# Attention heads taken in pairs on different halves of the array, and the last two experts loaded in 2 MB transfers, in a decoder layer with 32 experts

**Profiler page.** How to read it: one execution, slowest core, us unless ns; L and a number is a source line. 1 busy time by engine, 2 the same in 40 slices (tenths; PEclk the granted TensorE clock), 3 DMA queues, 4 the chain that set the end, 5 groups by cost and what they waited for, 6 DMA issues and landing times.

```text
span 1278.5 us, 15244 instructions
## 1 busy us (share of the span) xinstructions
PE 1204.3 (94%) x6204; PEld 609.9 (48%) x6204; DVE 409.0 (32%) x817; ACT 244.3 (19%) x482; POOL 5.6 (0%) x25
## 2 busy tenths in 40 slices
PE   6999999999999999999999889989999998999897
PEld 5889877877953433333333333333333333333332
DVE  7742555546522221122222112212222221122123
ACT  6543445523510100000010000000001000000002
POOL 1000000000000000000000000000000000000000
PEclk9999999999999999999999999999999999999999
DMA  9645422134899999999999999999999999999994
GB/s 325 235 115 183 147 91 108 67 132 161 329 412 410 428 428 432 431 423 437 428 430 433 432 430 432 432 433 429 432 433 430 432 431 430 435 428 431 434 424 188
DMA packets 45004, 450.75 MB, mean 353 GB/s; under 512 B 10085, under 2 KB 11397, under 8 KB 30501
## 3 DMA queue, kind: packets, MB, share of 16 engines
q1 hardware_dynamic: 44932, 449.71, 84.6%
HBM read 448.64 MB, written 1.05 MB: 352 GB/s over the span
## 4 chain that ended last, share of the span: by engine, by line
PE 64%; DMA 32%; DVE 2%; issue 1%; ACT 1%; SPq 0%; DVEq 0%
DMA ring<-in_w_gate_up 23%; PE ps L1972 22%; PE ps L2012 10%; DMA extra<-in_w_gate_up 7%; PE ps L1539 5%; PE ps L1541 4%; PE ps L1540 4%; PE ps L1633 3%; PE ps L1924 3%; PE ps L1887 3%; DMA ring<-in_w_in 1%; PE ps L1800 1%; PE ps L1764 1%; PE ps L1994 1%; PE ps L1775 1%
## 5 line engine op out<-in xcount | busy, mean ns | idle before, releaser
L1378 DVE TENSOR_TENSOR xs<-ps,xs 128x1024 f32<-128x1024 f32 x64 | 78.2, 1224 | 539.8 <-PE ps L1924 539.8
L1972 PE MATMUL ps<-ring,mT 128*64 128x512 f32 x768 | 180.0, 606 | 20.0 <-DMA ring<-in_w_gate_up 20.0
L1972 PE MATMUL ps<-ring,hT 128*64 128x512 f32 x768 | 176.1, 597 | 13.1 <-DMA ring<-in_w_gate_up 13.0
L2012 PE MATMUL ps<-ring,early 128*64 128x512 f32 x768 | 170.1, 595 | 0.0
L914 ACT ACTIVATE early<-ps 128x512 f32<-128x512 f32 x32 | 19.1, 597 | 590.5 <-PE ps L1994 590.4
L1972 PEld LDWEIGHTS ps<-ring,mT 128*64 128x64 f32 x768 | 54.1, 138 | 134.9 <-issue 126.6
L1972 PEld LDWEIGHTS ps<-ring,hT 128*64 128x64 f32 x768 | 52.9, 136 | 123.4 <-issue 112.6
L2012 PEld LDWEIGHTS ps<-ring,early 128*64 128x64 f32 x768 | 53.1, 137 | 99.9 <-issue 99.9
L1539 PE MATMUL ps<-hT_high,ring_high 128*128 128x256 f32 x288 | 86.2, 299 | 1.2 <-PE ps L1541 0.9
L1540 PE MATMUL ps<-hT_low,ring_high 128*128 128x256 f32 x288 | 82.0, 285 | 0.0
L1541 PE MATMUL ps<-hT_high,ring_low 128*128 128x256 f32 x288 | 81.9, 284 | 0.0
(11 more groups left out here) (307 smaller groups left out, 1310.7 us busy)
## 6 DMA issues: line engine op xcount, KB each, us to landing
ring<-in_w_gate_up SPq DMA_DIRECT2D x41, 4096.0 KB, 30.2
ring<-in_w_down SPq DMA_DIRECT2D x20, 4096.0 KB, 29.7
extra<-in_w_gate_up SPq DMA_DIRECT2D x13, 4096.0 KB, 28.7
ring<-in_w_gate_up SPq DMA_DIRECT2D x14, 2048.0 KB, 12.0
extra<-in_w_down SPq DMA_DIRECT2D x7, 4096.0 KB, 29.8
ring<-in_w_in SPq DMA_DIRECT2D x11, 2048.0 KB, 8.9
ring<-in_w_down SPq DMA_DIRECT2D x7, 2048.0 KB, 14.5
extra<-in_w_gate_up SPq DMA_DIRECT2D x5, 2048.0 KB, 11.4
```

The source lines that it names most:

```text
L1378: v.tensor_tensor(xs[:, b, :], ps[:, bank:bank + 2, :].rearrange("p h n -> p (h n)"), xs[:, b, :], ALU.add).then_inc(signal, 1)
L1972: i = mm(ps[half, k, :], x_of[:, c, :], every_other(block, h), start=c == 0, stop=c == KC - 1)
L2012: i = mm(ps[half, 5, :], lhs, w[:, 1024 * r + 512 * h:1024 * r + 512 * h + 512], start=s == 0 and r == 0, stop=s == 1 and r == 3)
```

**Timings so far.**

| what | value |
|---|---|
| time, median of 3 | 1279.97 us (1279.69 to 1280.81) |
| the profiled execution, its time and its span | 1280.17 us, 1278.5 us |
| busy over the span: PE, PEld, DVE, ACT | 1204.3, 609.9, 409.0, 244.3 us |
| 200 to 250 us: PE, DVE, ACT, loads | 49.70, 27.25, 26.20 us, 85 GB/s |
| 360 to 390 us: PE, DMA share | 30.00 us, 0.98 |
| 520 to 1200 us: PE, DMA share, loads | 635.15 us, 1.00, 431 GB/s |
| granted clock, 150 to 480 us | 1.00 |
| scores of one sparse unit, from its first matmul (217.76) to the filler behind it (219.00) | 1.24 us |
| weight load (PEld), mean: values L1800 and L1801, scores L1762 and L1764 | 134, 137, 184, 184 ns |
| landing of the 4 MB loads of gate and up, median | 30.2 us |

**Task.**

```python
h = rms_norm(x, g_mix[l])
parts = jnp.split(h @ w_in[l], IN_OFFSETS, axis=-1)
...
gates = jax.nn.sigmoid((merge_l + b_merge[l]).astype(jnp.float32))
g_nsa, g_fox, g_mem_br = jnp.split(gates, N_MIXERS, axis=-1)
merged = (g_nsa * (o_nsa @ w_branch_nsa[l])
          + g_fox * (o_fox @ w_branch_fox[l])
          + g_mem_br * (o_mem @ w_branch_mem[l]))
x = x + merged @ w_out[l]
x = x + moe_ffn(rms_norm(x, g_ffn[l]), ...)
...
# one expert of moe_ffn
gu = xt @ w_gate_up[e] + b_gate_up[e]
g = jnp.minimum(gu[:, 0::2], SWIGLU_LIMIT)
u = jnp.clip(gu[:, 1::2], -SWIGLU_LIMIT, SWIGLU_LIMIT)
act = (u + 1.0) * g * jax.nn.sigmoid(SWIGLU_ALPHA * g)
return act @ w_down[e] + b_down[e]
```

**Patch.** The units go in an order by pairs in which both belong to different groups of keys (row halves of the array in the scores) and have heads of different parity (column halves in the value products). All engines step by pairs: the scores, transposes and values of both units stand together, with two fillers between. The matmuls of a pair alternate. The last two experts, not only the last, are fetched in single blocks; the loops over the experts end one earlier, and a bias product of the first eight experts stands at other items.

```diff
         def closes(q, j):
-            return isinstance(q, int) and 2 * GE * q + j == NE - 1
+            return isinstance(q, int) and 2 * GE * q + j >= NE - 2
...
-        units = ([("slc" if br == 0 else "win", h) for h in range(NH) for br in range(2)]
+        units = ([(kind, h) for two in ((0, 5), (1, 4), (2, 7), (3, 6)) for kind in ("slc", "win") for h in two]
                  + [("mem", h) for h in range(MH)] + [("fox", h) for h in range(FH)])
...
@@ block.sync, last_blocks
-                for s in range(4):
-                    sp.wait_ge(ring_used, freed + first + s)
-                    half_load(NE - 1, s, s)
-                for s in range(2):
-                    sp.wait_ge(ring_used, freed + first + 4 + s)
-                    half_load(NE - 2, KC // 2 + s, 4 + s)
+                for e in (NE - 2, NE - 1):
+                    first = BLOCKS * e - 2
+                    for s in range(4):
+                        sp.wait_ge(ring_used, freed + first + s)
+                        half_load(e, s, (first + s) % SLOTS)
+                    for s in range(2):
+                        sp.wait_ge(ring_used, freed + first + 4 + s)
+                        half_load(e - 1, KC // 2 + s, (first + 4 + s) % SLOTS)
...
@@ ScalarE
+            for p in range(UPAIRS + 1):
+                gated = p < UPAIRS and tiles_of(p)[0] < MT
+                if p >= 2:
+                    copy_heads(p - 2)
+                if gated:
+                    gate_tanh(tiles_of(p)[0])
+                if p >= 1:
+                    for u in (2 * p - 2, 2 * p - 1):
+                        copy_transposed(u)
+                if p < UPAIRS:
+                    for u in (2 * p, 2 * p + 1):
+                        exponentials(u)
+                if gated:
+                    gate_tanh(tiles_of(p)[1])
...
@@ VectorE
+            for p in range(UPAIRS):
+                tiles = tiles_of(p)
+                merging = tiles[0] < MT
+                for u in (2 * p, 2 * p + 1):
+                    maxima(u)
+                if p and tiles_of(p - 1)[0] >= MT:
+                    branch_of_tile(tiles_of(p - 1)[3])
+                if merging:
+                    if tiles[0] + 2 < MT:
+                        low_of_merge(tiles[0] + 2)
+                    gate_of_tile(tiles[0])
+                else:
+                    branch_of_tile(tiles[0])
+                    branch_of_tile(tiles[1])
+                for u in (2 * p, 2 * p + 1):
+                    normalised(u)
...
@@ TensorE, scores of a pair (memory heads stay one after the other)
-                mm(bank[:, 0:P], q[:, 0:P], k[:, 0:P], start=True, stop=False)
-                mm(bank[:, 0:P], identb[:], causal[:], start=False, stop=True)
-                mm(bank[:, P:3 * P], q[:, P:T], k[:, :], start=True, stop=False)
-                mm(bank[:, 2 * P:3 * P], identb[:], causal[:], start=False, stop=True).then_inc(score_done, 1)
+                for u in pair:
+                    mm(ps[:, u % 2, 0:P], q[u][:, 0:P], k[u][:, 0:P], start=True, stop=False)
+                for u in pair:
+                    mm(ps[:, u % 2, 0:P], identb[:], causal[:], start=False, stop=True)
+                for u in pair:
+                    mm(ps[:, u % 2, P:3 * P], q[u][:, P:T], k[u][:, :], start=True, stop=False)
+                for u in pair:
+                    mm(ps[:, u % 2, 2 * P:3 * P], identb[:], causal[:], start=False, stop=True).then_inc(score_done, 1)
...
@@ TensorE, values of a pair
+                if kind == "slc":
+                    for u in pair:
...
+                        mm(bank[u][out_rows[u], 0:T], vcmp[quarter, h // REP, :], pcT[quarter, h // 4, :],
+                           start=True, stop=False)
+                for u in pair:
+                    mm(bank[u][out_rows[u], 0:T], v0[u], probT[:, u % 2, 0:T], start=kind in ("fox", "mem"), stop=False)
+                for u in pair:
...
+                        i = mm(bank[u][out_rows[u], P:T], v1[u], probT[:, u % 2, T:T + P], start=False,
+                               stop=kind != "slc")
...
-            for s in range(len(units) + 1):
-                if s < len(units):
-                    scores(s)
-                    filler()
-                if s >= 1:
-                    transposed(s - 1)
-                if s < len(units):
-                    filler()
-                if s >= 1:
-                    values(s - 1)
+            for p in range(UPAIRS + 1):
+                if p < UPAIRS:
+                    scores(p)
+                    filler()
+                    filler()
+                if p >= 1:
+                    for u in (2 * p - 2, 2 * p - 1):
+                        transposed(u)
+                if p < UPAIRS:
+                    filler()
+                    filler()
+                if p >= 1:
+                    values(p - 1)
```

More of the change, by code:

```diff
@@ L450, in hybrid_layer, with tiles_of, heads_of_unit @@
         BRANCH = {nsa0: ("b_nsa", 0, 0), mem0: ("b_mem", 2, 8), fox0: ("b_fox", 1, 4)}
-        def tiles_ending(s):
-            last = 2 * (MT - PRE) // 2
-            return [PRE + s] if s < last else [nsa0 + 2 * (s - last) + k for k in range(2)] if s < len(units) else []
+        def tiles_of(p):
+            last = (MT - PRE) // 2
+            return [PRE + 2 * p, PRE + 2 * p + 1] if p < last else [nsa0 + 4 * (p - last) + k for k in range(4)]
         def nsa_gate(kind, h):
             return glg[:, :, 3 * h + {"cmp": 0, "slc": 1, "win": 2}[kind]]
-        closing = {u: (u // 4 if k in ("slc", "win") else 4 + h // 2 if k == "fox" else 8 + h)
-                   for u, (k, h) in enumerate(units)
-                   if (k == "win" and h % 2) or (k == "fox" and h % 2) or k == "mem"}
+        def heads_of_unit(u):
+            kind, h = units[u]
+            return 8 + h if kind == "mem" else 4 + h // 2 if kind == "fox" else h // 2
+        closing = {max(w for w in range(len(units)) if heads_of_unit(w) == heads_of_unit(u)): heads_of_unit(u)
+                   for u in range(len(units))}
+        opening_unit = {min(w for w in range(len(units)) if heads_of_unit(w) == j): j for j in closing.values()}
         closed = {}
@@ L466, in hybrid_layer @@
             closed[u] = len(closed)
+        bank_of_heads = {closing[u]: closed[u] for u in closed}
         @block.sync
@@ L603, in _ @@
                     first_down(j, s)
-            for j in range(GE, 2 * GE - 1):
+            for j in range(GE, 2 * GE - 2):
                 item(0, 0, j)
             with sp.Fori(1, PAIRS) as q:
-                for j in range(-1, 2 * GE - 1):
+                for j in range(-2, 2 * GE - 2):
                     item(0, q, j)
@@ L613, in _ @@
                 with sp.Fori(1, LEVELS) as level:
-                    for j in range(2 * GE - 1):
+                    for j in range(2 * GE - 2):
                         item(level, 0, j)
                     with sp.Fori(1, PAIRS) as q:
-                        for j in range(-1, 2 * GE - 1):
+                        for j in range(-2, 2 * GE - 2):
                             item(level, q, j)
@@ L810, in _, with exponentials, copy_transposed, copy_heads @@
             a.activation(pcT[:], ps[:, 2, :].rearrange("p (q t) -> p q t", q=2), ACT.Copy).then_inc(pcT_ready, 1)
-            for s in range(len(units) + 1):
-                if s < len(units):
[L814 to L824, removed]
-                if s >= 1:
[L826 to L833, removed]
+            def exponentials(u):
+                a.wait_ge(bias_ready, u + 1)
+                if u >= 2:
+                    a.wait_ge(probT_done, u - 1)
+                bank, mem_unit = ps[:, u % 2, :], units[u][0] == "mem"
+                for q, (c0, c1) in enumerate(((0, 256), (256, 512)) if mem_unit else ((0, 128), (128, 384))):
+                    i = a.activation(prob[:, u % 2, c0:c1], bank[:, c0:c1], ACT.Exp, scale=MSCALE if mem_unit else SCALE,
+                                     bias=st_nb[:, u, q:q + 1], accum_out=st_sum[:, u, q:q + 1])
+                i.then_inc(exp_done, 1)
+            def copy_transposed(u):
+                a.wait_ge(probT_done, u + 1)
+                n = 512 if units[u][0] == "mem" else 384
+                a.activation(probT[:, u % 2, 0:n], ps[:, 2 + u % 2, 0:n], ACT.Copy).then_inc(probT_ready, 1)
+            def copy_heads(p):
+                for u in (2 * p, 2 * p + 1):
                     if u in closing:
@@ L1160, in _ @@
             gate_of_tile(2)
-            low_of_merge(4)
+            low_of_merge(PRE)
+            gate_of_tile(PRE - 1)
+            low_of_merge(PRE + 1)
             nstep = [0, 0]
-            nmax = 0
             v.wait_ge(cum_copied, 2)
-            for s in range(len(units) + 1):
-                if s < len(units):
[L1169 to L1208, removed]
@@ new lines, in maxima @@
+            def maxima(u):
+                kind, h = units[u]
+                v.wait_ge(score_done, u + 1)
+                bank = ps[:, u % 2, :]
```

(153 more changed lines are left out.)

17 lines of the change are left out of this document (10 added, 7 removed).

**Predicted.** The prediction took dense TensorE work in attention, ahead of the expert load stream, to bound the kernel. Its sum was 1280 - 11 (overlap) + 3 (coarser chain) - 2 (closing transfers) = 1270 us, range 1262 to 1277.

**After the run.** Change in run time: -1.5%.

The changed kernel takes 1261.38 us (median, 1259.09 to 1262.92) against 1280.39 us for the kernel before, measured beside it: 19.0 us less, ratio 0.9846 with a 95% interval of 0.9827 to 0.9864. The prediction was 1270 us with a range from 1262: the direction was right, the gain was nearly double the one forecast, and the time lies just under the range.

The account below looks back on a forecast made before the run.

Parts of the forecast that it names:

- What bounds the kernel: Attention stage: TensorE is dense (49.70 of 50 us busy), so time saved before the last head moves the end by as much.
- The overlap itself: Attention, 256-column matmuls on different halves: weight loads limit overlap; 0.6 us less per selected unit's values, 0.3 per window or forget unit.
- The scores: Scores of the sixteen sparse units: 0.25 us less each, as two full-array mask products interrupt the overlap.
- The discount from 13.6 to 11 us: Attention savings: 13.6 us at best, counted as 11 because f32 products come as two instructions on one half in a row.
- The coarser chain: Attention: two softmax units behind the closing drain and branch fillers waiting for VectorE behind two maxima cost 3 us together.
- Other terms that the prediction set at nothing: Attention stage: among them, memory units and forget scores (65 rows) were said to gain nothing.
- The closing transfers: Last expert but one: 2 MB halves remove most of TensorE's 1.34 and 1.51 us waits for 4 MB loads; 2 us.
- The way to slower: Attention: VectorE's and ScalarE's two-unit chains outlast two fillers, 1 us stall in 14 pair steps, little overlap; 1284 us; slower 0.06.

**Why the gain was nearly double the one predicted.**

The main cause of the 19 us is that matmuls of two heads on different halves of TensorE's array run at the same time, in a stage where TensorE is hardly ever idle (49.70 of 50 us busy from 200 to 250 us) and everything behind it moves along. From the first scores to the closing branch projection the kernel went from 161.2 to 141.1 us; with the same schedule and order of matmuls but both heads of a pair on the same halves it took 154.0 us (1274.79 us in all), so 12.8 us (153.98 less 141.14) are the overlap of halves (12.2 when only the part from the third unit's scores on is taken, which had the full clock in every run). On that same part another 4.9 us (149.1 to 144.3 us) come from letting the matmuls of a pair alternate, and 1.9 us (151.0 to 149.1 us) from the schedule by pairs; the prediction had neither. The 4.9 us are 4.7 in the scores, where nothing overlaps, and 2.7 in the selected heads' values, where the products on 15 rows lie on different row quarters and overlap, less 2.4 us of new waits.

**What bounds the kernel: right.** The prediction said that TensorE is dense in attention and that what it saves there moves the end by as much. The stage gave 20.0 us, the time 19.0; from the closing branch projection to the end the spans are 974.1 and 974.5 us. The first expert load, which waits for the last head, went out at 284.4 us instead of 303.9.

**The overlap itself: right mechanism, terms too small.** The prediction took it from the expert stage, where 512-column matmuls on alternating halves took 0.229 us against a mean of 0.597. For the shorter ones here it set weight loads of 0.134 and 0.184 us one behind the other as the limit. That step failed. Four loads for two halves take 0.20 us, two for one half took 0.19: the loads overlap as the matmuls do, and a pair's values cost what one head's cost (window heads 0.80 us against 0.79, selected heads 1.38 against 1.36). The Trainium skill's page TensorEngine Tiling (Array Packing), section Key Properties, says that different tiles can execute weight loads and matmuls in parallel; the trace agrees, with those two numbers. Per unit the values saved 0.66 us for the selected heads (forecast 0.6) and 0.39 for window and forget heads (forecast 0.3).

**The scores: the term that was mis-sized most.** The prediction gave 0.25 us per sparse unit, as the mask products interrupt the overlap. Measured: a pair went from 2.48 to 1.37 us, 0.555 per unit, 8.9 us over sixteen units against 4.0 forecast. Of the 1.11 us of a pair 0.64 are the overlap of row halves (2.01 with alternating matmuls on the same row half) and 0.47 are saved without any overlap: the order has fewer changes between products on half of the array and on all of it, each of about 0.15 us. The prediction named the mask products as a nuisance to the overlap and did not see that the new order also halves their own cost.

**The discount from 13.6 to 11 us: wrong.** The prediction's terms for values and scores summed to 13.6 us, and it counted only 11, as f32 products come as two instructions on the same half in a row. That costs nothing: even with all four instructions of one window head ahead of those of the other, a pair's values took 0.81 us, as they did alternating (0.80). Summed as measured, the terms are 8 x 0.66 + 16 x 0.39 + 16 x 0.555 = 20.4 us, where the prediction had 13.6 at best.

**The coarser chain: the waits came, a gain beside them was missed.** The prediction took off 3 us for two things: two softmax units behind the closing drain, and branch fillers that wait for a VectorE read behind two maxima. The branch fillers do wait, 1.7 us idle, which costs 2.4 us start to start. The closing drain waits 0.6 and 0.5 us as before, but takes longer: 3.7 us from the values of the last pair but one to the closing projection, where it was 3.2 us from the values of the last unit but one. So nearly all of the 3 us is there. What the prediction left out is that larger blocks also save time: with the schedule by pairs alone, without alternation or other halves, the part of the stage from the third unit's scores on took 149.1 us against 151.0 for the same work, and no branch filler waited; the fillers were the largest part, 84.5 us from start to start against 87.1. Other terms that the prediction set at nothing are, in the changed kernel, 0.7 us less for the forget scores, 0.4 more for the memory scores and 0.9 more for the transposes. With the waits and the gain of the fillers they nearly cancel: the stage gave 20.0 us where the terms above sum to 20.4.

**The closing transfers: not seen in the time.** The prediction gave them 2 us. Alone they measured 1282.69 us against 1280.59 (ratio 1.0010, 0.9996 to 1.0024), and the attention part without them 1258.84 us, where all of the change took 1261.38; both pairs lean towards slower, neither clearly. The traces show the tail 1.0 to 1.6 us shorter; the waits of 1.34 and 1.51 us for the last expert but one are gone, but 1.76 us of waits for loads appear in the last expert. Finer transfers let TensorE start earlier and wait later; the loads ran at 431 GB/s and a DMA share of 1.00 before the change and after it.

**The way to slower did not come.** The prediction named 1 us of stall in each of 14 steps with little overlap, 1284 us. Its sum does not follow from its terms: 1280 + 14 is 1294, and little overlap and 2 us at the end do not take off 10. The trace shows the three waits above and the full overlap.

So of the miss of 9 us, 4.9 are the scores' term, 1.9 the values', 2.6 the discount and 2.6 the chain (taken at 3 us, where the terms and the stage differ by 0.4); 2 us of closing gain that the time does not show and 1 us between stage and end go the other way.

**What to carry to other kernels.**

When two independent products each use half of TensorE's rows or columns, pair them on different halves and put them next to each other: here such a pair cost what one cost, weight loads included, with nothing to discount for loads or for two instructions on one half in a row. Products on all of the array between them (a mask through an identity) kept them from overlapping, and each change cost time itself; collect them, even where nothing can overlap (2.61 to 2.01 us for a pair's scores). Price the schedule as well as its waits. Smaller last transfers only moved the waits here; look for those that appear behind the ones that went.

**What was not expected of the hardware.**

- Weight loads for different halves overlap: 0.20 us for four of 64 columns, 0.19 for two.
- A change between 64-row and full-array products costs about 0.15 us; the same change of data type on 65 rows costs 0.03.
- Eight instructions of value products (128 rows) on alternate column halves took 0.80 us; with four of one head first and four of the other behind 0.81. The second head's work starts with the first's, ahead of its place in the program. With a product on 15 rows between the two heads' runs they followed one another (2.70 us for a selected pair).
- Ahead of the first scores, behind 32 small matmuls of 15 columns (2.48 us), the changed kernel was granted half the clock (1.2 GHz) from 134.4 to 137.8 us, which the profile before does not show there. Four of the five other kernels by pairs show it there too, so it is not the halves that bring it; what does stays open. It made up most of why its first scores start at 143.74 us against 143.21 although those small matmuls ran a microsecond earlier. In columns PE, PEld, DVE, ACT, POOL (busy us), granted clock, DMA share, GB/s, the changed kernel:

```profile
134.30:137.60 3.30, 3.30 (x17) 3.30 (x17) 2.66 (x9) 0.40 (x1) 0.00 (x0) 0.51 0.00 1
```

and the kernel before, with twice the matmuls in the same time:

```profile
134.30:137.60 3.30, 3.30 (x34) 3.27 (x33) 2.72 (x6) 0.41 (x2) 0.00 (x0) 1.00 0.08 27
```
